# Experts' rows by indirect DMA through DRAM instead of one-hot products, one expert at a time

## The diff under test

Two scratches are made in DRAM: XTD (512 rows of 1024) and YS (16 x 128 rows of 1024 and one row of zeros).

- **Ahead of the experts.** ACT no longer makes XTH and POOL no longer makes XTL; XT goes to XTD by two ACT-issued DMAs. XN and XT (named XNR and XT) lie where XH and XL lie. IOTA comes by DMA. From the picks and ranks DVE builds one-hots of slot (ONEHOT, 1024 columns) and of expert and round (CODE, 3 steps of 512 columns), in about fourteen steps, and PE turns these by eight products into LIST (the token of each slot) and SLOT_SHARE. POS is the place in YS of each token's two results.
- **Loads.** The E_PANEL buffers are twelve and stand apart from RAW. The first expert's twelve panels and the three constants of the second block are issued once PE has done the first product with the router's panel (`ring_free`), ahead of routing. Every later panel waits for the same panel of the expert before. The order of the panels in DRAM is by expert, no longer by pair.
- **The loop** takes one expert at a time, 16 in straight line. POOL gathers each expert's 128 rows from XTD by an indirect DMA into one of four XROW buffers; PE transposes them (eight, into TURN) between the up and the down product of the expert before; ACT copies them to XG. The products with weights are as before. ACT scales OUT and DVE scales DEN into YSB, ACT stores that to YS.
- **Behind the loop** POOL gathers the two result rows of each token, eight indirect DMAs of 128 rows, DVE sums the two, PE transposes (32) and DVE adds to X in eight steps of 512 columns.

SEL, its transposes, shares, gathering and scattering by products, YH and YL are gone. The core of the diff:

```diff
-PAIR = 2
-E_PANELS = 3 * FT_MOE * PAIR
-E_SLOTS = 6
+E_PANELS = 3 * FT_MOE
+ROW_SLOTS = 4
...
+            E_PANEL = [plain(f"E_PANEL{i}", PANEL) for i in range(E_PANELS)]
+            XROW = [plain(f"XROW{i}", D) for i in range(ROW_SLOTS)]
+            XG, HID, GACT = plain("XG", KD * P), plain("HID", T), plain("GACT", T)
+            YSB = [plain(f"YSB{i}", D) for i in range(2)]
...
+        YG = [rows[:, t * D:(t + 1) * D] for rows in (XNR, XT) for t in range(QT)]
...
+        XTD = nc.dram_tensor("XTD", (T, D), F32).ap()
+        YS = nc.dram_tensor("YS", (EXPERTS * P + 1, D), F32).ap()
...
+            def expert_panel(e, p):
+                sp.wait_ge(panel_done, c.now(panel_done, 1 - E_PANELS))
+                c.skip(panel_done)
+                sp.dma_start(E_PANEL[p], panel(a["experts"], e * E_PANELS + p)).then_inc(weights_in[p], c.add(weights_in[p], 16))
...
+            sp.wait_ge(panel_done, c.now(panel_done))
+            sp.wait_ge(zeros_ready, c.next(zeros_ready))
+            sp.dma_start(YS[EXPERTS * P:].rearrange("o (a b) -> (o a) b", b=MEM), C[0:D // MEM, 0:MEM]).then_inc(zero_row_in, c.add(zero_row_in, 16))
+            sp.dma_start(IOTA, a["iota"]).then_inc(iota_in, c.add(iota_in, 16))
...
+            for p in range(E_PANELS):
+                sp.dma_start(E_PANEL[p], a["experts"][p]).then_inc(weights_in[p], c.add(weights_in[p], 16))
+            c.skip(panel_done, E_PANELS)
+            sp.wait_ge(rounds_ready, c.next(rounds_ready))
+            rounds = sp.value_load(ROUNDS, min_val=1, max_val=QT)
+            with c.loop("experts", rounds * EXPERTS - 1) as e:
+                for p in range(E_PANELS):
+                    expert_panel((e + 1) % EXPERTS, p)
...
-            for d in range(KD):
-                pool.wait_ge(turned_copied, c.next(turned_copied))
-                low, high, whole = (ap.rearrange("p (t f) -> p t f", t=QT)[:, :, d * P:(d + 1) * P] for ap in (XTL, f32(XTH), XT))
-                pool.tensor_tensor(low, whole, high, ALU.subtract).then_inc(low_ready, c.add(low_ready))
...
+            with c.loop("rounds", rounds):
+                for e in range(EXPERTS):
+                    if e == 0:
+                        pool.wait_ge(cur_ready, c.next(cur_ready))
+                    pool.wait_ge(rows_turned, c.now(rows_turned, 2 - 2 * ROW_SLOTS))
+                    c.skip(rows_turned, 2)
+                    pool.sem_inc(gather_begun, 1)
+                    pool.wait_ge(xt_stored, stored_rows)
+                    at = rows_in[e % ROW_SLOTS]
+                    pool.indirect_dma_start(XROW[e % ROW_SLOTS], None, XTD, bass.IndirectOffsetOnAxis(CUR[:, e:e + 1], 0)).then_inc(at, c.add(at, 16))
+                c.skip(y_out0, EXPERTS // 2 * 16)
+                c.skip(y_out1, EXPERTS // 2 * 16)
+                pool.wait_ge(pos_ready, c.next(pos_ready))
+                pool.wait_ge(y_out0, c.now(y_out0))
+                pool.wait_ge(y_out1, c.now(y_out1))
+                pool.sem_inc(gather_begun, 1)
+                pool.wait_ge(zero_row_in, zero_row)
+                for t in range(QT):
+                    for k in range(2):
+                        at = k * QT + t
+                        pool.indirect_dma_start(YG[at], None, YS, bass.IndirectOffsetOnAxis(POS[:, at:at + 1], 0)).then_inc(
+                            y_in[t], c.add(y_in[t], 16))
...
+                    if ring_free and j == 0:
+                        mm.then_inc(panel_done, c.add(panel_done, E_PANELS))
...
+            def rows_to_columns(e):
+                at = rows_in[e % ROW_SLOTS]
+                pe.wait_ge(at, c.next(at, 16))
+                for half in range(2):
+                    for d in range(KD // 2):
+                        mm = pe.transpose(TURN[half][:, d * P:(d + 1) * P], tile(XROW[e % ROW_SLOTS], half * KD // 2 + d, P), IDENT[:, :])
+                    mm.then_inc(rows_turned, c.add(rows_turned))
+            def expert(e):
+                pe.wait_ge(xg_ready, c.next(xg_ready, 2))
+                for p in range(2 * FT_MOE):
+                    up, f = divmod(p, FT_MOE)
+                    pe.wait_ge(weights_in[p], c.next(weights_in[p], 16))
+                    ps = UPS[f // 2][:, f % 2 * P:(f % 2 + 1) * P] if up else GATES[:, f * P:(f + 1) * P]
+                    for k in range(KD):
+                        mm = pe.matmul(ps, tile(E_PANEL[p], k, P), tile(XG, k, P), start=(k == 0), stop=(k == KD - 1))
+                    mm.then_inc(panel_done, c.add(panel_done))
+                if e + 1 < EXPERTS:
+                    rows_to_columns(e + 1)
+                for half, (ps, taken) in enumerate(((OUT, y_taken0), (DEN, y_taken1))):
+                    pe.wait_ge(taken, c.now(taken))
+                    c.skip(taken)
+                    for f in range(FT_MOE):
+                        p = 2 * FT_MOE + f
+                        if half == 0:
+                            if f % 2 == 0:
+                                pe.wait_ge(hidden_ready, c.next(hidden_ready))
+                            pe.wait_ge(weights_in[p], c.next(weights_in[p], 16))
+                        mm = pe.matmul(ps[:, :], tile(HID, f, P), tile(E_PANEL[p], half), start=(f == 0), stop=(f == FT_MOE - 1))
+                        if half == 1:
+                            mm.then_inc(panel_done, c.add(panel_done))
+                        elif f == FT_MOE - 1:
+                            mm.then_inc(half_done, c.add(half_done))
...
+            for j in range(2 * QT):
+                mm = pe.matmul(ps[:, 0:2 * CODES], ONEHOT[:, j], CODE[:, j], start=(j == 0), stop=(j == 2 * QT - 1))
...
+                for t in range(QT):
+                    pe.wait_ge(summed, c.next(summed))
+                    if t >= 2:
+                        pe.wait_ge(added, c.next(added, 2))
+                    for half, bank in enumerate(GEMM if t % 2 == 0 else SCORE):
+                        for d in range(KD // 2):
+                            mm = pe.transpose(bank[:, d * P:(d + 1) * P], tile(YG[t], half * KD // 2 + d, P), IDENT[:, :])
+                        mm.then_inc(z_turned, c.add(z_turned))
...
-                act.copy(high, whole).then_inc(turned_copied, c.add(turned_copied))
+                if d % 4 == 3:
+                    act.wait_ge(turned_taken, c.now(turned_taken))
+                    part = slice((d - 3) * P, (d + 1) * P)
+                    act.dma_start(XTD.rearrange("(t p) d -> p t d", p=P)[:, :, part],
+                                  XT.rearrange("p (t f) -> p t f", t=QT)[:, :, part]).then_inc(xt_stored, c.add(xt_stored, 16))
...
+            def columns_in():
+                for half in range(2):
+                    act.wait_ge(rows_turned, c.next(rows_turned))
+                    act.copy(tile(XG, half), TURN[half][:, :]).then_inc(xg_ready, c.add(xg_ready))
+                columns_in()
+                act.wait_ge(cur_ready, c.next(cur_ready))
+                for e in range(EXPERTS):
+                    act.wait_ge(panel_done, c.next(panel_done, FT_MOE))
+                    act.activation(GACT, GATES[:, :], ACT.Silu).then_inc(gate_act, c.add(gate_act))
+                    c.skip(panel_done, 2 * FT_MOE)
+                    if e + 1 < EXPERTS:
+                        columns_in()
+                    act.wait_ge(half_done, c.next(half_done))
+                    if e >= 2:
+                        act.wait_ge(y_out[e % 2], c.now(y_out[e % 2]))
+                    act.activation(tile(YSB[e % 2], 0), OUT[:, :], ACT.Copy, scale=CUR_SHARE[:, e:e + 1]).then_inc(y_taken0, c.add(y_taken0))
+                    act.wait_ge(y_taken0, c.now(y_taken0))
+                    act.wait_ge(y_taken1, c.next(y_taken1))
+                    act.dma_start(YS[e * P:(e + 1) * P], YSB[e % 2]).then_inc(y_out[e % 2], c.add(y_out[e % 2], 16))
...
+            step(v.tensor_tensor(ONEHOT, IOTA.unsqueeze(1).to_broadcast([P, 2 * QT, P]), b8(slots, P), ALU.is_equal))
+            chain(v.tensor_tensor(CODE[:, :, CODES:2 * CODES], IOTA[:, 0:CODES].unsqueeze(1).to_broadcast([P, 2 * QT, CODES]),
+                                  b8(codes, CODES), ALU.is_equal))
+            step(v.tensor_tensor(CODE[:, :, 0:CODES], CODE[:, :, CODES:2 * CODES], b8(vec("tok", 0, 2 * QT), CODES), ALU.mult))
...
+            def add_turned(t):
+                for half, bank in enumerate(GEMM if t % 2 == 0 else SCORE):
+                    v.wait_ge(z_turned, c.next(z_turned))
+                    at = X[:, :].rearrange("p (d t) -> p d t", d=KD)[:, half * KD // 2:(half + 1) * KD // 2, t * P:(t + 1) * P]
+                    v.tensor_tensor(at, bank[:, :].rearrange("p (d t) -> p d t", d=KD // 2), at, ALU.add).then_inc(added, c.add(added))
...
+                v.tensor_copy(CUR_SHARE, SLOT_SHARE[:, bass.ds(r * EXPERTS, EXPERTS)]).then_inc(share_ready, c.add(share_ready))
+                v.tensor_copy(CUR, LIST[:, bass.ds(r * EXPERTS, EXPERTS)]).then_inc(cur_ready, c.add(cur_ready))
...
```

(41 more changed lines are left out.)

252 lines of the change are left out of this document (86 added, 166 removed).

## The program it belongs to

```python
def hierarchical_moe(h, w_rg, b_rg, w_re, b_re, w1, w3, w2):
    '''h: (N, D). Top-1 expert group, then top-2 experts inside it; SwiGLU experts.
    Assignments sorted by expert into expert-pure row blocks (no dropping).'''
    ...
    def expert_block(args):
        xblk, e = args
        return (jax.nn.silu(xblk @ w1[e]) * (xblk @ w3[e])) @ w2[e]

    yb = lax.map(expert_block, (xb, blk_e)).reshape(P, D)
    out = jnp.zeros((N + 1, D), f32).at[row_tok].add(yb.astype(f32) * row_w[:, None])
```

## Where the time went without the edit

| | us |
|---|---|
| median of 3 runs (lowest, highest) | 3275.93 (3275.39, 3276.64) |
| the profiled execution | 3276.04 |
| its span, first to last instruction | 3274.2 |
| PE / DVE / ACT / POOL busy | 3012.9 / 1467.6 / 799.2 / 1008.8 |

### Its profile

The page is one execution under the profiler, slowest core; times in us unless marked ns, Lnnn a source line. Parts: engine busy times, 40 slices in busy tenths (PEclk is TensorE's granted clock), DMA queues, the critical chain, the costliest instruction groups (busy, mean ns, idle before and its releaser), DMA issues.

```text
span 3274.2 us, 40376 instructions
## 1 busy us (share of the span) xinstructions
PE 3012.9 (92%) x14394; PEld 2408.0 (74%) x14394; DVE 1467.6 (45%) x1877; ACT 799.2 (24%) x1156; POOL 1008.8 (31%) x395
## 2 busy tenths in 40 slices
PE   5888776999999599999999999999999999899997
PEld 4565455877887488887777888888888777688886
DVE  7455555112111642473227642474246332664247
ACT  3333331011001321213332222222122233222121
POOL 2221121000000244443333444444444333344442
PEclk8899887999999799999999999999999999999998
DMA  3111111654565232232222332323233222233232
GB/s 119 47 41 55 37 41 71 206 200 176 187 211 178 74 101 90 93 109 73 82 77 78 96 104 88 106 81 98 94 96 106 77 86 73 77 93 105 86 99 79
DMA packets 87046, 326.66 MB, mean 100 GB/s; under 512 B 9664, under 2 KB 10816, under 8 KB 86592
## 3 DMA queue, kind: packets, MB, share of 16 engines
q1 hardware_dynamic: 86976, 325.71, 30.2%
HBM read 323.58 MB, written 2.10 MB: 99 GB/s over the span
## 4 chain that ended last, share of the span: by engine, by line
issue 62%; PE 18%; POOL 15%; DVE 2%; DMA 1%; ACT 1%; POOLq 1%; DVEq 0%; SPq 0%
POOL WL L422 15%; PE TURN L646 3%; PE SCORE L646 3%; PE GEMM L646 2%; PE GEMM L673 1%; PE SCORE L632 1%; PE DEN L660 1%; DMA E_PANEL<-experts 1%; PE GEMM L483 1%; PE OUT L660 1%; PE GEMM L485 1%; PE GEMM L484 1%; PE TURN L632 1%; PE GEMM L623 0%; POOLq L163 0%
## 5 line engine op out<-in xcount | busy, mean ns | idle before, releaser
L422 POOL TENSOR_TENSOR WL<-RAW,WH 128x1024 fp32r<-128x1024 f32 (+1 forms) x379 | 993.1, 2621 | 1644.6 <-ACT WH L898 1644.6
L483 PE MATMUL GEMM<-XH,WH 128*128 128x512 f32 x2152 | 857.3, 398 | 37.2 <-POOL WL L422 32.0
L484 PE MATMUL GEMM<-XL,WH 128*128 128x512 f32 x2152 | 844.0, 392 | 0.0
L485 PE MATMUL GEMM<-XH,WL 128*128 128x512 f32 x2152 | 843.8, 392 | 0.0
L898 ACT CAST WH<-RAW 128x1024 fp32r<-128x1024 f32 (+1 forms) x379 | 417.9, 1104 | 1374.5 <-PE GEMM L485 1358.0
L483 PEld LDWEIGHTS GEMM<-XH,WH 128*128 128x128 f32 x2152 | 408.6, 190 | 132.9 <-issue 37.4
L485 PEld LDWEIGHTS GEMM<-XH,WL 128*128 128x128 f32 x2152 | 408.0, 190 | 86.8
L484 PEld LDWEIGHTS GEMM<-XL,WH 128*128 128x128 f32 x2152 | 408.7, 190 | 85.6 <-issue 2.5
L483 PE MATMUL GEMM<-AH,WH 128*128 128x512 f32 (+1 forms) x1072 | 424.6, 396 | 50.8 <-DVE AL L1245 18.0
L484 PE MATMUL GEMM<-AL,WH 128*128 128x512 f32 (+1 forms) x1072 | 420.3, 392 | 0.0
L485 PE MATMUL GEMM<-AH,WL 128*128 128x512 f32 (+1 forms) x1072 | 419.8, 392 | 0.0
(11 more groups left out here) (312 smaller groups left out, 2818.1 us busy)
## 6 DMA issues: line engine op xcount, KB each, us to landing
RAW<-up SPq DMA_DIRECT2D x176, 512.0 KB, 3.5
E_PANEL<-experts SPq DMA_DIRECT2D x128, 512.0 KB, 4.5
RAW<-mix SPq DMA_DIRECT2D x96, 512.0 KB, 3.5
RAW<-down SPq DMA_DIRECT2D x64, 704.0 KB, 4.0
RAW<-experts SPq DMA_DIRECT2D x64, 512.0 KB, 4.4
RAW<-panels SPq DMA_DIRECT2D x43, 512.0 KB, 3.6
AR<-bias SPq DMA_DIRECT2D x16, 320.0 KB, 3.8
X<-xT SPq DMA_DIRECT2D x1, 2048.0 KB, 11.1
```

The source lines that it names most:

```text
L422: pool.tensor_tensor(WL[slot][:, 0:width], RAW[slot][:, 0:width], f32(WH[slot][:, 0:width]), ALU.subtract).then_inc(split_lo, c.add(split_lo))
L483: pe.matmul(ps, whb, hi, start=(begin and j == 0), stop=False)
L484: pe.matmul(ps, whb, lo, start=False, stop=False)
L485: mm = pe.matmul(ps, wlb, hi, start=False, stop=(end and j == len(blocks) - 1))
```

## Timing with the edit

Run time went down by 4.3%.

The changed kernel takes 3133.7 us (median of 4 runs, 3129.7 to 3136.1), the kernel before 3275.7 on the same chip (4 runs): a ratio of 0.957, 95% interval 0.956 to 0.958, so 142 us less. Forecast was 3137. In a second set of five runs the changed kernel took 3132.4 against 3274.9 (0.956, interval 0.955 to 0.958). Medians of before moved between 3273.7 and 3275.7 from set to set.

The account below looks back on a forecast made before the run. PE was taken to bound the expert stage. Experts 352.7, clock 3.5 and tail 25.1 make 381.3 us against 512.4, so -131.1; with the start's -7.9, -139.0 from 3276.04 gives 3137 us, own range 3124 to 3150.

Parts of the forecast that it names:

- The bound: Expert stage: PE bounds it, not the weight loads; a third of the stage is data movement done as arithmetic.
- The steady part: Experts' loop: 22.1 us of PE per expert, from 14.3 gate/up, 6.9 down and 0.9 transposes, waits costed at nothing.
- The covers named: Experts' loop: copies, HID's second half, stores, panel landings and row gathers hide under PE's work, costing nothing.
- The bytes: Experts' loop: 7.34 MB per expert takes 19.1 us at 385 GB/s or 21.6 at 340, both under 22.1.
- The cover is thin: Experts' loop: at 340 GB/s the transfers lie under PE's 22.1 us by only 0.5 us.
- DMA becomes the bound: Rival, experts: at 293 GB/s an expert takes 25.1 us, +48 us and +4 in the tail, 3189 us; chance 0.10.
- The clock: First expert products: PE starts at half clock after idleness, adding 3.5 us.
- The start: Routing to first expert product: begins at 552.2 instead of 560.07, -7.9 us (-11.5 to -3.0), with 6.9 for the first gather.
- The tail: Last down product to the memset: 25.1 us, 15.0 of them for eight gathers; between 20 and 104.
- Behind the stage: After the experts: nothing changes, as the first product waits for WL in ACT's order, not for a load.
- Slow gathers: Rival, start and tail: a gather costs POOL G us in turn; 3221 us at 11.8, 3213 at 10.9; chance 0.09.
- the third: Rival, experts: gathers outlast an expert, slower than before; formula reaches 3276 us at G = 17.9; chance 0.03.

Follow-up runs that it names:

- fewer products alone: Kernel before, gathering with 8 of its 64 one-hot products per pair and scattering four of eight blocks, buffers and loads unchanged: 3192.8 us, 0.975.
- the late fill: Changed kernel, with the first twelve panels asked for only once the number of rounds is known: 3137.6 us, 0.958 against the kernel before.
- the pass put back: Changed kernel, with POOL again doing eight unused subtractions over 128x512 in the place of L433: 3136.9 us, 0.958 against the kernel before.
- the last version: Changed kernel with the next stage's first panels split early, POOL's half after the last addition to X, plus 47 idle PE products: 3123.5 us, 0.953.

## Afterwards

### Why the prediction was right, step by step

*The bound*. Right, and shown from both sides: fewer products alone gave -81 us, six buffers cost nothing, the late fill 3.7. The products that make up the rest of the 142 us were not taken away by themselves; for them the bound rests on the same chain of waits.

*The steady part*: 22.1 forecast, 22.03 measured. The covers named all held; PE's only wait in the experts' products is 0.8 us, for the first XG. Weight panels land in 6.2 us at the median against the 20 us they have. "At most 6.9" did not hold for the landing: the longest took 16.3, with twelve asked for at once (9.5 with six), and it cost nothing.

*The bytes.* "The cover is thin" was wrong. I made a limit of 340 GB/s by dividing 255 by its share of 0.75 in the earlier trace rows. The changed kernel shows share 0.94 at 331 GB/s, which divides to 352, and yet 7% and 14% more bytes fit with no loss. PE waited only where the queues gave 409 to 412 GB/s (share 1.03); at 411 an expert's 7.34 MB would need 17.9 us of 22.03, an estimate. The rival "DMA becomes the bound" deserved less than its 0.10.

*The clock*: 3.5 us forecast. The first 96 products took 13.88 us against 10.72 in the steady state: 3.2. In the ten traces of kernels without idle products they took 12.35 to 13.91, so 3.2 is near the upper end of a spread that the forecast did not have. The experts took 354.8 in all against a forecast of 356.2.

*The start*: -7.9 forecast, -9.6 measured (45.85 us from the common step before, 36.25 after). Ranks start 7.2 us sooner, exactly as the slow DVE steps of the earlier trace rows had it; the pass put back undid 5.3 of it, in the same eight steps. In between, DVE's added steps took 5.2 us (5.5 forecast), the turning products 3.8 (3.6), and to the first gather 2.2 (1.7). The mis-sized term is the gather itself: 6.9 taken, 4.3 measured from issue to the first transpose. I had taken the longest landing of a panel in the earlier trace rows, for the 128 addresses; POOL makes them in 0.94 to 1.12 us, and the landing is that of any 512 KB load.

*The tail*: 25.1 forecast, 23.7 measured, with two terms that I had for the wrong reason. The store lands in 2.6 us, not the 4.4 of the earlier trace rows; the queues moved nothing from 900 to 903. The gathers took the forecast 15.0 us (906.65 to 921.66), but not as 6.9 + 3 x 2.7 of transfer: POOL issues one each 1.24 us (0.94 busy, 0.30 between), the eighth at 915.42, and that one lands 6.2 later. From 909 to 921 the queues moved 339 GB/s, not 385. That both ways of counting give 15.0 is luck.

*Behind the stage*: nothing, as forecast. PE's first product stays 35.35 us behind the memset in both traces.

*Slow gathers*, the second rival, and the third: G, what a gather costs POOL in turn, is 1.24 us, where the break-even with before was 17.9. The Trainium skill (GPSIMD Engine Reference, Performance pitfalls for Q7 kernels) has some 102 cycles per index for separate small reads, which made the 3213 us rival; the trace does not agree for an indirect DMA of whole rows, 0.94 us of POOL for 128 indices.

*Sum*: the stage came out 4.4 us better than forecast (start 1.7, clock and experts 1.4, tail 1.4); the rest of the distance to the profiled 3129.7 is the 2.9 us of chance ahead. The median of 3133.7 lies in both ranges that the prediction names, 3124 to 3150 and 3122 to 3185. The 3122 does not come out of its own terms: start and tail at their lower ends are 3.6 and 5.1 us less, which gives 3128.

What stays open: why the pass that was put back slowed DVE's steps less than L433 did, and why the clock was low in the tail and at 534 to 538 of the last version.

### What to carry to other kernels

When rows are moved by one-hot products and PE has no idle time, count those products: they are the gain of an indirect DMA. The DMA's own price here lay ahead of the stage (one gather, 4.3 us) and behind it (a store and eight gathers, 19 us), not in it. A DMA share of 0.94 does not say that the queues are near their end: add bytes until something waits before you believe in a limit. Place POOL's subtractions where DVE has no step on the path.

### What the runs showed of the hardware

- An indirect DMA of 128 rows of 4 KB costs POOL 0.94 us and a pitch of 1.24, and lands in 4.2 to 5.7 us in the steady stage. With twelve panels asked for just ahead, the rows of the first were turned 8.0 us after its issue instead of 4.3, and the slowest of the 16 landed in 14.5.
- Mixed loads, stores and row gathers of 512 KB moved 409 to 412 GB/s for tens of us at a DMA share of 1.03. At a share of 0.94 and 331 GB/s, 14% more bytes still fitted with no wait.
- A DVE sum of 128x1024 with two inputs took 5.74 us beside a POOL subtraction, 1.21 to 1.24 without; in routing, small steps took 0.7 to 1.0 instead of 0.2, a one-input TENSOR_SCALAR among them, and reductions lost nothing. The Trainium skill (GPSIMD Engine Reference, Key points) has the contention, and the trace agrees. It ended with POOL's pass: the sum was done 1.1 us behind it, and the small steps behind it took 0.22 again.
- The granted clock was 0.68 in the mean of 4 us (between the 1.2 and 2.4 GHz levels) in which PE was busy throughout with float32 products of 512 columns whose result nobody reads, right behind 4 us at 0.89, most of them with products of 16 columns; it was 1.00 in the 4 us after.
